# The end of a three-mixer block on one core: the last two slices of the last linear, the final norm and the stores in two halves of 256 tokens

## The edit

The last two slices of the last linear are split off. The eight banks are closed after slice 20 of 22 and added to the residual as 512-token tiles. Then the last two slices are done together, first for tokens 0 to 255 (all eight banks, six matmuls of 256 tokens each) and then for tokens 256 to 511; before the first of these TensorE waits until both last weight tiles are split. Each half has its own adds, squares, sums, root, reciprocal, spreading, scaling and stores of 128 KB. Those of the first half are placed among the second half's work: its sums behind the fifth bank, its spreading behind the seventh; its scaling behind the second half's last add. VectorE scales all eight tiles of the first half; of the second, VectorE scales six and GpSimd two.

```diff
@@ -139,6 +139,9 @@
 
 
 KEPT = {1: 0, 2: 1, 3: 1}
+
+
+SIDES = (slice(0, S // 2), slice(S // 2, S))
 
 
 HALVES = (slice(0, P // 2), slice(P // 2, P))
@@ -306,7 +309,7 @@
         CV = carve(o + 12292, 2, S)
         SA = carve(o + 13316, 2, S)
         TU = carve(o + 14340, 2, S)
-        SQ6 = [CV[:, 0], CV[:, 1], SA[:, 0], SA[:, 1]]
+        SQ8 = [CV[:, 0], CV[:, 1], SA[:, 0], SA[:, 1], RMS, SQ[:, 1], SQ[:, 0], TU[:, 0]]
 
         TB = KW
 
@@ -435,10 +438,13 @@
                     sp.wait_ge(tile_split, w - RAW)
                 sp.dma_start(raw[:, w % RAW], a["w"][stored(w)]).then_inc(raw_in[w % RAW], 16)
 
+            for k in range(KT):
+                sp.wait_ge(out_d, k + 1)
+                sp.dma_start(a["out"][:, k, SIDES[0]], R[:, k, SIDES[0]]).then_inc(out_done, 16)
             for k in range(OUT_DVE):
-                sp.wait_ge(out_d, k + 1)
-                sp.dma_start(a["out"][:, k, :], R[:, k, :]).then_inc(out_done, 16)
-            sp.wait_ge(out_done, 16 * KT)
+                sp.wait_ge(out_d, KT + k + 1)
+                sp.dma_start(a["out"][:, k, SIDES[1]], R[:, k, SIDES[1]]).then_inc(out_done, 16)
+            sp.wait_ge(out_done, 16 * 2 * KT)
 
 
         @block.gpsimd
@@ -568,14 +574,20 @@
                 if w == W0["wo_m"]:
                     gated(range(2, 6))
 
-            for n in (0, 2):
-                pool.wait_ge(sq_ready, 8 * 6 + n + 2)
-                nc.gpsimd.tensor_tensor(SQ6[n], SQ6[n], SQ6[n + 1], ALU.add).then_inc(sq_pairs, 1)
+            for n, m in ((0, 1), (2, 3), (4, 5), (6, 7), (0, 2), (4, 6)):
+                if m == n + 1:
+                    pool.wait_ge(sq_ready, 8 * 6 + m + 1)
+                else:
+                    pool.wait_ge(sq_pairs, m // 2 + 1)
+                nc.gpsimd.tensor_tensor(SQ8[n][:, SIDES[0]], SQ8[n][:, SIDES[0]], SQ8[m][:, SIDES[0]], ALU.add).then_inc(sq_pairs, 1)
+            for n in (0, 2, 4):
+                pool.wait_ge(sq_ready, 8 * 7 + n + 2)
+                nc.gpsimd.tensor_tensor(SQ8[n][:, SIDES[1]], SQ8[n][:, SIDES[1]], SQ8[n + 1][:, SIDES[1]], ALU.add).then_inc(sq_pairs, 1)
 
             pool.wait_ge(rstd_copied, 1)
             for n, k in enumerate(range(OUT_DVE, KT)):
                 pool.wait_ge(gained, n + 1)
-                nc.gpsimd.tensor_tensor(R[:, k], R[:, k], rstd[:], ALU.mult).then_inc(out_p, 1)
+                nc.gpsimd.tensor_tensor(R[:, k, SIDES[1]], R[:, k, SIDES[1]], rstd[:, SIDES[1]], ALU.mult).then_inc(out_p, 1)
 
 
         @block.scalar
@@ -1039,23 +1051,28 @@
             times_gain(lambda k: (freed, T0["swa_o"] + k + 1), "g_ffn1", "swa_o")
             ffn(1, 5)
 
-            for n, k in enumerate(LEFT):
-                act.wait_ge(down_added, KT + n + 1)
-                if n == 7:
-                    act.wait_ge(sq_acc, 7 * 6 + 1)
-                nc.scalar.activation(SQ6[n] if n < 4 else RMS if n == 4 else SQ[:, n % 2], R[:, k], ACT.Square
-                                     ).then_inc(sq_ready, 1)
+            def last_root(side):
+
+                act.wait_ge(sq_sum, 7 + side)
+                nc.scalar.activation(tok_std[:, 2 * side:2 * side + 2], PS[:, 4 + 2 * side:6 + 2 * side, 0], ACT.Sqrt,
+                                     scale=1.0 / D, bias=eps).then_inc(std_ready, 1)
+
             nc.scalar.activation(warm, eps, ACT.Sqrt)
-            act.wait_ge(sq_sum, 7)
-            nc.scalar.activation(tok_std, PS[:, 4:8, 0], ACT.Sqrt, scale=1.0 / D, bias=eps).then_inc(std_ready, 1)
-            act.wait_ge(sq_ready, 8 * 7)
+            for side, cols_ in enumerate(SIDES):
+                for n, k in enumerate(LEFT):
+                    act.wait_ge(down_added, KT * (side + 2) + n + 1)
+                    nc.scalar.activation(SQ8[n][:, cols_], R[:, k, cols_], ACT.Square).then_inc(sq_ready, 1)
+                    if side and n == 4:
+                        last_root(0)
+            last_root(1)
+            act.wait_ge(sq_ready, 8 * 8)
             for k in range(OUT_DVE, KT):
-                nc.scalar.mul(R[:, k], R[:, k], col("g_fin", k)).then_inc(gained, 1)
-            act.wait_ge(rstd_spread, 2)
-            nc.scalar.copy(rstd[:], psum(3)).then_inc(rstd_copied, 1)
+                nc.scalar.mul(R[:, k, SIDES[1]], R[:, k, SIDES[1]], col("g_fin", k)).then_inc(gained, 1)
+            act.wait_ge(rstd_spread, 3)
+            nc.scalar.copy(rstd[:, SIDES[1]], PS[:, 3, SIDES[1]]).then_inc(rstd_copied, 1)
             for k in range(OUT_DVE, KT):
                 act.wait_ge(out_p, k - OUT_DVE + 1)
-                act.dma_start(a["out"][:, k, :], R[:, k, :]).then_inc(out_done, 16)
+                act.dma_start(a["out"][:, k, SIDES[1]], R[:, k, SIDES[1]]).then_inc(out_done, 16)
 
 
         @block.vector
@@ -1686,8 +1703,9 @@
                 for f in range(FT):
                     if f + 4 < FT:
                         rest(f + 4)
-                if layer == 0:
-                    masks_and_sinks()
+                if layer:
+                    return
+                masks_and_sinks()
                 for n, k in enumerate(LEFT):
                     if n < KT - 1:
                         dve.wait_ge(down_mm, (KT - 1) * layer + n + 1)
@@ -1761,16 +1779,33 @@
             add_square(5, KT - 1)
             inverse(5, rstd[:])
             ffn(1)
-            for k in range(5, KT):
-                dve.wait_ge(sq_ready, 8 * 6 + k + 1)
-                dve.wait_ge(sq_acc, 7 * 6 + k - 5)
-                nc.vector.tensor_tensor(RMS, RMS, SQ[:, k % 2], ALU.add).then_inc(sq_acc, 1)
-            dve.wait_ge(std_ready, 7)
-            nc.vector.reciprocal(tok_rstd, tok_std).then_inc(rstd_ready, 1)
+
+            def last_inverse(side):
+
+                dve.wait_ge(std_ready, 7 + side)
+                nc.vector.reciprocal(tok_rstd[:, 2 * side:2 * side + 2], tok_std[:, 2 * side:2 * side + 2]).then_inc(rstd_ready, 1)
+
+            for n, k in enumerate(LEFT):
+                dve.wait_ge(*((down_mm, KT - 1 + n + 1) if n < KT - 1 else (tile_used, W0["down1"] + FT - 2)))
+                nc.vector.tensor_tensor(R[:, k], psum(k), R[:, k], ALU.add).then_inc(down_added, 1)
+            for side, cols_ in enumerate(SIDES):
+                for n, k in enumerate(LEFT):
+                    dve.wait_ge(down_mm, 2 * (KT - 1) + KT * side + n + 1)
+                    nc.vector.tensor_tensor(R[:, k, cols_], PS[:, k, cols_], R[:, k, cols_], ALU.add).then_inc(down_added, 1)
+                    if side and n == 5:
+                        last_inverse(0)
             dve.wait_ge(sq_ready, 8 * 7)
             dve.wait_ge(rstd_spread, 1)
+            for k in range(KT):
+                nc.vector.scalar_tensor_tensor(R[:, k, SIDES[0]], R[:, k, SIDES[0]], col("g_fin", k), PS[:, 4, SIDES[0]],
+                                               ALU.mult, ALU.mult).then_inc(out_d, 1)
+                if k == 5:
+                    last_inverse(1)
+            dve.wait_ge(sq_ready, 8 * 8)
+            dve.wait_ge(rstd_spread, 2)
             for k in range(OUT_DVE):
-                nc.vector.scalar_tensor_tensor(R[:, k], R[:, k], col("g_fin", k), psum(2), ALU.mult, ALU.mult).then_inc(out_d, 1)
+                nc.vector.scalar_tensor_tensor(R[:, k, SIDES[1]], R[:, k, SIDES[1]], col("g_fin", k), PS[:, 2, SIDES[1]],
+                                               ALU.mult, ALU.mult).then_inc(out_d, 1)
 
 
         @block.tensor
@@ -2391,7 +2426,7 @@
                 wd, xd = W0[sd], X0[sd]
                 linear(st, 2 * FT, q)
                 order = sorted(range(KT), key=lambda k: last_in_bank(k, st, 2 * FT))
-                for f in range(FT):
+                for f in range(FT - 2 if layer else FT):
                     s, x = (wd + f) % SPL, f % 4
                     pe.wait_ge(tile_split, wd + f)
                     pe.wait_ge(xh_ready, xd + f + 1)
@@ -2407,11 +2442,12 @@
                         ins.then_inc(tile_used, 1)
                         continue
                     pe.wait_ge(xl_ready, xd + f + 1)
-                    for n, k in enumerate(LEFT if f == FT - 1 else range(KT)):
+                    last = FT - 3 if layer else FT - 1
+                    for n, k in enumerate(LEFT if f == last else range(KT)):
                         mm(psum(k), WH[:, s, k], XH[:, x], start=False, stop=False)
                         mm(psum(k), WH[:, s, k], XL[:, x], start=False, stop=False)
-                        ins = mm(psum(k), WL[:, s, k], XH[:, x], start=False, stop=(f == FT - 1))
-                        if f == FT - 1 and n < KT - 1:
+                        ins = mm(psum(k), WL[:, s, k], XH[:, x], start=False, stop=(f == last))
+                        if f == last and n < KT - 1:
                             ins.then_inc(down_mm, 1)
                     ins.then_inc(tile_used, 1)
 
@@ -2428,18 +2464,49 @@
             pe.wait_ge(o_done, len(NSA_UNITS) + len(SWA_UNITS))
             linear("swa_o", first=2)
             ffn(1, 5)
-            pe.wait_ge(down_added, KT + 4)
```

(50 more changed lines are left out.)

## What the kernel has to compute

```python
def rms_norm(x, g):
    xf = x.astype(jnp.float32)
    y = xf * lax.rsqrt(jnp.mean(xf * xf, axis=-1, keepdims=True) + EPS)
    return (y * g.astype(jnp.float32)).astype(x.dtype)
...
def conv_ffn(h, w_gu, conv_w, conv_b, w_down):
    a, u = jnp.split(h @ w_gu, 2, axis=-1)
    a = causal_depthwise_conv(a, conv_w, conv_b)
    return (jax.nn.silu(a) * u) @ w_down
...
        x = x + conv_ffn(h, ffn_w_gu[i], ffn_conv_w[i], ffn_conv_b[i], ffn_w_down[i])
    return rms_norm_2(x, norm_final)
```

## Baseline

| | |
|---|---|
| time, median of 3 runs | 1573.78 us (1573.59 to 1574.41) |
| the profiled execution's own time | 1573.27 us |
| span of the profiled execution | 1571.5 us |
| PE busy | 1550.1 us (99%) |
| DVE, POOL, ACT busy | 997.3, 695.2, 640.3 us (63, 44, 41%) |
| chain that ended last | PE 89%, DVE 4%, POOL 2%, issue 2%, ACT 2% |

### Its profile

One profiled execution on the slowest core, in us unless ns is written; L12 is line 12 of the kernel. 1 busy time (PEld: TensorE's weight loads), 2 busy tenths in 40 slices (PEclk: granted clock), 3 DMA queues, 4 the chain that ended last, 5 costly groups with the idle time before them and its releaser, 6 DMA issues.

```text
span 1571.5 us, 22287 instructions
## 1 busy us (share of the span) xinstructions
PE 1550.1 (99%) x8513; PEld 1260.3 (80%) x8513; DVE 997.3 (63%) x1597; ACT 640.3 (41%) x1228; POOL 695.2 (44%) x501
## 2 busy tenths in 40 slices
PE   9999999999999999999999999999999999999997
PEld 7888867888888777888888888887678888888886
DVE  5999455577935788666556564457946655656444
ACT  5232445644644788442222232244844222223233
POOL 3444304154433474444444444444654444444443
PEclk9999999999999999999999999999999999999998
DMA  7222201043221000123223223323012233222321
GB/s 282 95 94 94 81 14 54 27 173 116 94 81 54 28 3 3 40 93 97 94 95 102 98 94 107 99 90 96 27 55 94 94 99 104 94 94 95 103 97 54
DMA packets 37818, 133.90 MB, mean 85 GB/s; under 512 B 4752, under 2 KB 5200, under 8 KB 37200
## 3 DMA queue, kind: packets, MB, share of 16 engines
q1 hardware_dynamic: 35840, 125.65, 24.3%
q10 hardware_dynamic: 1872, 6.82, 1.2%
HBM read 130.35 MB, written 2.10 MB: 84 GB/s over the span
## 4 chain that ended last, share of the span: by engine, by line
PE 89%; DVE 4%; POOL 2%; issue 2%; ACT 2%; DMA 0%; SPq 0%; DVEq 0%; POOLq 0%; ACTq 0%
PE ps L1836 18%; PE ps L1838 18%; PE ps L1837 18%; PE ps L2412 5%; PE ps L2411 5%; PE ps L2413 5%; PE ps L2098 2%; PE ps L2350 2%; PE ps L1823 2%; PE ps L2316 2%; PE ps L2290 1%; DVE sb_arena L1077 1%; PE ps L1968 1%; ACT sb_arena L898 1%; DVE sb_x_lo L1069 1%
## 5 line engine op out<-in xcount | busy, mean ns | idle before, releaser
L566 POOL TENSOR_TENSOR sb_w_lo<-sb_raw,sb_w_hi 128x1024 fp32r<-128x1024 f32 x224 | 551.4, 2463 | 724.7 <-ACT sb_w_hi L597 678.6
L1836 PE MATMUL ps<-sb_x_hi,sb_w_hi 128*128 128x512 f32 x1272 | 498.1, 392 | 1.3 <-POOL sb_w_lo L566 1.3
L1838 PE MATMUL ps<-sb_x_hi,sb_w_lo 128*128 128x512 f32 x1272 | 495.2, 389 | 0.0
L1837 PE MATMUL ps<-sb_x_lo,sb_w_hi 128*128 128x512 f32 x1272 | 495.0, 389 | 0.0
L597 ACT CAST sb_w_hi<-sb_raw 128x1024 fp32r<-128x1024 f32 x226 | 237.7, 1052 | 613.3 <-PE ps L1838 406.6
L1836 PEld LDWEIGHTS ps<-sb_x_hi,sb_w_hi 128*128 128x128 f32 x1272 | 238.8, 188 | 53.2 <-issue 2.9
L1837 PEld LDWEIGHTS ps<-sb_x_lo,sb_w_hi 128*128 128x128 f32 x1272 | 238.9, 188 | 50.1 <-issue 1.0
L1838 PEld LDWEIGHTS ps<-sb_x_hi,sb_w_lo 128*128 128x128 f32 x1272 | 238.8, 188 | 49.7
L1658 DVE TENSOR_TENSOR sb_x_lo<-sb_arena,sb_x_hi 128x512 fp32r<-128x512 f32 x44 | 98.2, 2239 | 104.5 <-ACT sb_x_hi L963 104.5
L2413 PE MATMUL ps<-sb_x_hi,sb_w_lo 128*128 128x512 f32 x336 | 130.7, 389 | 0.0
L2411 PE MATMUL ps<-sb_x_hi,sb_w_hi 128*128 128x512 f32 x336 | 130.7, 389 | 0.0
(11 more groups left out here) (378 smaller groups left out, 2106.3 us busy)
## 6 DMA issues: line engine op xcount, KB each, us to landing
sb_raw<-in_w SPq DMA_DIRECT2D x227, 512.0 KB, 3.3
sb_arena<-in_cmp_w1k ACTq DMA_DIRECT2D x1, 2048.0 KB, 10.5
sb_arena<-in_cmp_w1v ACTq DMA_DIRECT2D x1, 2048.0 KB, 15.9
out<-sb_resid SPq DMA_DIRECT2D x6, 256.0 KB, 2.5
sb_resid<-in_x SPq DMA_DIRECT2D x5, 256.0 KB, 6.7
sb_arena<-in_pool_w SPq DMA_DIRECT2D x1, 1024.0 KB, 10.8
sb_arena<-in_invc SPq DMA_DIRECT2D x1, 1024.0 KB, 12.8
sb_resid<-in_x ACTq DMA_DIRECT2D x3, 256.0 KB, 6.5
```

What stands on the lines that cost most here:

```text
L566: nc.gpsimd.tensor_tensor(WL[:, w % SPL], raw[:, w % RAW], WH[:, w % SPL].bitcast(F32), ALU.subtract).then_inc(tile_split, 1)
L1836: mm(out, WH[:, s, k], XH[:, k], start=(k == 0), stop=False)
L1837: mm(out, WH[:, s, k], XL[:, k], start=False, stop=False)
L1838: ins = mm(out, WL[:, s, k], XH[:, k], start=False, stop=(k == KT - 1))
```

## Expected

TensorE was taken to bound the kernel up to its last matmul, then a serial tail. Last matmul +5.4 us, tail giving back 2.9 to 3.7, net +1.7 to +2.5: 1576.4 us, 1574.0 to 1579.0 in 8 of 10.

## On the chip

Change in run time: +0.21%.

The changed kernel takes 1577.20 us (median of 17 runs, 1576.52 to 1577.94), the kernel before 1573.96 us (17 runs, 1572.95 to 1575.05): ratio 1.0021, 95% interval 1.0014 to 1.0028, that is 3.2 us slower. The profiled execution took 1576.63 us, with a span of 1574.8 us (before 1571.5).

A forecast was written before the change was run, and what follows sets the result against it.

The forecast's parts named there:

- The stall: Before the last two slices: TensorE stands from 1546.7 to 1550.4 until the last weight tile is split, +3.7 us.
- The short matmuls: In the last two slices: 96 matmuls of 256 columns at 0.12 us each, 11.5 us instead of 10.9.
- The first half's sums and spreading inside the second half: Among the second half's matmuls on TensorE: this inserted work adds about 1.0 us before the last matmul.
- The tail: From last matmul to end of span: 10.2 to 11.0 us instead of 13.9, giving back 2.9 to 3.7.
- VectorE's chain: After the last matmul: last add 0.5, eight scalings with reciprocal 3.6, six scalings 2.5; 6.6 us instead of 9.8.
- The stores: At the very end: the last store needs about 4 us as before, or up to 0.8 more.
- The clock: Behind the stall: half speed for part of the first half could cost about 1.7 us more, outside the sum.

## Looking back

### Why the prediction was right

The forecast was 1576.4 us (1574.0 to 1579.0), slower than before by about 2.6 us; measured were 1577.20 us, slower by 3.2 us. The mechanism was the forecast one: a stall before the last two slices which, with the dearer work behind it, costs more than the shorter tail gives back. The size came out closer than its terms, which is luck in part (below).

The main cause: the changed kernel waits for the last weight tile's low part two slices before the end, where the kernel before waits one slice before it, and TensorE has nothing to do meanwhile. In the trace it stands 4.0 us (1546.64 to 1550.67), and its clock falls to half. With the first half's matmuls of the last slice but one put ahead of that wait, and everything else of the change kept, the kernel took 1572.16 us: 5.0 us less than the changed kernel and 1.7 us less than the kernel before. With the wait alone put into the kernel before, it took 1578.81 us, 5.0 us more than without it.

Point by point:

- **The stall** was forecast at 3.7 us, from the end of GpSimd's subtraction at 1550.3; it was 4.0 us. The tile can't come sooner: only two split tiles are held, so the cast at 1546.89 waits for the last matmul of the slice before the last two, and cast (1.05 us) and subtraction (2.34 us) follow one another; TensorE starts 0.3 us later.
- **The short matmuls** were forecast at 0.12 us each and start every 0.12 us at full clock, so 96 of them take 0.6 us more than 48 of 512 columns (11.5 against 10.9 us).
- **The first half's sums and spreading inside the second half** were forecast at 1.0 us; with the slower restart behind each they took about 1.2 us (0.8 for the sums, 0.2 for the spreading, 0.1 behind each).
- **The tail** was forecast 2.9 to 3.7 us shorter. That sum has a slip: 6.6 us of VectorE and 4 to 4.8 us behind it make 10.6 to 11.4 us and not 10.2 to 11.0, so its own terms give 2.5 to 3.3. From the end of the last matmul (1565.07) to the end of the span it took 9.7 us, against 13.9 before: 4.2 us shorter. VectorE's chain was about as computed (the last scaling ends 6.2 us after the last matmul, forecast 6.6). The stores were mis-sized: a store of half the bytes landed in 1.9 us (median; 2.5 before), the last one of the SP queue in 2.4 (3.6 before), while 4 us and up to 0.8 more were allowed from the last scaling to the end. It took 3.5 us, although the SP queue, busy for 0.45 us with each issue, issued the last store only 0.9 us after the last scaling was done. The 3.79 us that the forecast read as the price of six issues followed VectorE, which finished a full tile every 0.66 us; one issue there took 0.34 us (median).
- **The clock** stood as a risk of 1.7 us outside the sum. It came: full matmuls stopped, and 4 us later the granted clock was 0.50, as in the kernel before behind its last linear. In the profiled execution sixteen matmuls ran at 0.21 us, a loss of 1.4 us. By medians it is 2.4 us, a restart some 0.2 us sooner included: with matmuls of no use put into the wait the clock stayed at 1.00 and the kernel took 1574.84 us. This term, left out of the sum, and what the tail gave back beyond its terms (0.9 to 1.7 us) cancel in part; so the forecast lies closer to the result than its terms do, and that part is luck.

The pieces add up for the profiled execution: 4.0 of standing, 1.4 of low clock, 0.6 of short matmuls, 1.2 of inserted work make 7.2 us later at the last matmul. The trace has 7.5, of which 0.1 lies ahead of the change; 0.2 are not located. The tail gives 4.2 back, and the spans differ by the 3.3 that remain.

The Trainium skill, in "TensorE: Matmul & The Clock Gate", Part 1, says that the array's clock is gated by how busy it has been, half being what it gets when idle. The trace agrees: 1.00 in the changed kernel until TensorE had stood for 4 us, 0.50 behind it, and 1.00 throughout where the same wait was filled.
The same page of the Trainium skill, in the section "Back-to-back issue gap", gives for a matmul by itself a spacing of N / 1.2 GHz at half clock, which is an estimate of 213 ns for 256 columns; the trace shows 0.21 us. For full clock the formula of the Trainium skill is N / 2.4 GHz + 2.5 ns, an estimate of 109 ns; the trace shows 0.12 us in this stream, where each matmul has a weight load of its own, and the measurement decides.

What stays open: how long the low clock lasts in a given run. The 17 runs of the changed kernel fall into eight of 1576.5 to 1576.9 us with a mean granted clock of 0.997 and nine of 1577.2 to 1577.9 us with 0.996; the profiled one is of the first kind. Against the median of the eight, filling the wait won 1.9 us, against that of the nine 2.7. That the nine had a longer low stretch behind the stall fits this, but no trace of one was taken, and the clock can differ in the tail too: of the 21 runs of the kernel before, which has no such stall, those up to 1573.9 us had 0.997 and those from 1574.0 on 0.996.

### What to carry to other kernels

Before moving the last pieces of a stream together, look up when the last operand is made: with two buffers its preparation starts only when the piece two before is used up, and one full piece of work must stand between to hide it (here 1.05 + 2.34 us against 5.4 us for a slice). If a stall must stay, put work that needs nothing new into it: 2.9 us of real matmuls moved into it turned a loss of 3.2 us into a gain of 1.7 us, and even discarded matmuls won 2.4 us through the clock. Splitting a serial end into two halves does pay (the tail was 4.2 us shorter), but only what is left after its price ahead of the last matmul: 0.6 us for the short matmuls, 1.2 us for the work put between them, and here the stall.

### What the runs showed of the hardware

- The long stalls here cost more than their length. After 4.0 us of standing the clock was low for 3.3 us of work (1550.67 to 1554.00) in the changed kernel. In the kernel before with the wait alone it was low from about 1549.2 (worked out from the mean of 0.68 between 1548.5 and 1550.5) to 1556.0, 5.6 us of it work; that trace is of the slowest of five runs. Standing for 1.0 us, where half a slice had been put ahead of the wait, left it at 1.00.
- Stores issued one straight after another held the SP queue for 0.45 us each (median), stores that each waited for VectorE first for 0.34 us, though these were twice as large. The changed kernel's stores, 128 rows of 256 floats (duration in ns, least, median, most):

```profile
L443 SPq DMA_DIRECT2D out<-sb_resid x8: 348/446/452, 1565.9 to 1569.3; - x8
L446 SPq DMA_DIRECT2D out<-sb_resid x6: 439/448/450, 1569.8 to 1572.2; - x6
```

  and those of the kernel before, 128 rows of 512 floats:

```profile
L440 SPq DMA_DIRECT2D out<-sb_resid x6: 332/338/502, 1564.2 to 1567.5; - x6
```

  The shortest of the changed kernel, 0.35 us, is its first, which found the queue idle, and on ScalarE's queue a store of 256 floats took 0.37 us and one of 512 floats 0.38. So the size alone does not explain the 0.45 us; whether the dense issue does was not tested. VectorE finishes a half tile every 0.39 us, so the queue, not VectorE, paces the last stores; the last leaves at 1572.2, when the last scaling has been over since 1571.3. Whether other queues would help was not tried.
